# A feed-forward of weights split into high and low parts: the low parts of the output chunks move from GpSimd to VectorE

## The chip, the cores and the metric

The program runs on the 8 cores of one Trainium2 chip, four to a die. Each core computes 128 of the 1024 output tokens by itself, so there is no exchange between cores. The metric is the device time of the slowest core in microseconds (us), the median over runs.

TensorE is called PE here, VectorE DVE, ScalarE ACT and GpSimd POOL, as the profile does; SP is the engine that issues most DMAs.

## What is computed

One layer of a diffusion backbone: modulated norms, an input projection, four token mixers with gates, an output projection, and then the feed-forward, in which the change lies. Cut to that:

```python
def swiglu(h, w_ffn_in, w_ffn_out):
    a, up = jnp.split(h @ w_ffn_in, 2, axis=-1)
    return (jax.nn.silu(a) * up) @ w_ffn_out

# in reference(), SEQ = 1024, D_MODEL = 1024, D_FF = 2816
x = x + g1 * x_mix
x = x + g2 * swiglu(modulate(rmsnorm(x, g_norm2[l]), sh2, sc2), w_ffn_in[l], w_ffn_out[l])
```

All inputs are float32.

## The kernel before

**High and low parts.** A float32 product is made of three matmuls on a shorter format, `fp32r`. Each operand is cut into a high part (rounded to fp32r) and a low part (the rest); `mm3` (lines 703 to 706) adds high x high, high x low and low x high into one PSUM bank. For weights the high part is a copy on ACT (`chunk_hi`), and the low part is a subtraction, the chunk less its high part, which is written back over the chunk in place.

**Chunks and slots.** Weights come in chunks of 128 x 2048 float32 (1 MB), in the order of the list `CHUNKS`, through a ring of slots in SBUF. In the feed-forward the ring has eleven slots. SP issues the load of a chunk when the chunk that was in its slot has been read by PE, that is eleven chunks ahead. High parts have a ring of four slots of their own (`HI_SLOTS`); `hi_free` makes ACT wait until PE has read the chunk that stood there four chunks before.

**The feed-forward.** D_FF = 2816 is cut into FG = 11 groups of 256, i = 0 to 10. A group has two chunks of the input weights, ("fi", 2i) and ("fi", 2i+1), and one of the output weights, ("fo", i). PE's order is written out by hand:

```python
for i in range(FG):
    hidden(i, 0)
    if i:
        hidden_turn(i - 1)
    hidden(i, 1)
    if i:
        ffn_out(i - 1)
hidden_turn(FG - 1)
ffn_out(FG - 1)
```

- `hidden(i, kh)` is twelve matmuls on one "fi" chunk: a and up of group i, for half of the 1024 inputs.
- ACT makes silu(a) into `sg`, DVE multiplies it by up into `gh` (line 1764).
- `hidden_turn(i)` transposes `gh` into PSUM (line 602). ACT copies the high part to `gT_hi`, DVE makes the low part `gT_lo` (`turned_lo`, line 1752).
- `ffn_out(i)` is twelve matmuls of `gT_hi` and `gT_lo` with the "fo" chunk. It waits for `gT_lo`.

ACT's order in a group i (1 to 9): high part of fi 2i+2, `gT_hi` of i-1, high part of fi 2i+3, silu of i, high part of fo i. DVE's: low part of fi 2i+2, `gT_lo` of i-1, low part of fi 2i+3, `gh` of i.

**Who makes a low part** is said by `splitter(kind, i)` (line 150 on): two letters, the engine of the high part and that of the low part, a for ACT, d for DVE, p for POOL. In before "fo" chunks but the last are "ap": at the end of its program POOL goes through all chunks of `OWN_SPLIT` whose mark is "ap", waits for ACT's high part, and subtracts (line 594). DVE's low parts are made by `chunk_lo` (line 1683). `parts`, which PE calls ahead of a chunk's matmuls, waits for DVE's count `s_lod` or POOL's count `s_lop`, by the same mark.

Of the kernel before, what the change touches and what calls it, by code (L numbers as in the profile page):

```python
# [51 lines left out]
FG = FF // 256  # L52
# [100 lines left out]
def splitter(kind, i):  # L153

    if kind == "branch" and i < 4:
        return "pp"
    return "ap" if kind == "fo" and i < FG - 1 or kind in ("branch", "wo") and i % 2 else "ad"


def split_rank(kind, i, part):  # L160

    eng = splitter(kind, i)[part]
    return sum(1 for c in OWN_SPLIT[:OWN_SPLIT.index((kind, i)) + 1] if splitter(*c)[part] == eng)
# [7 lines left out]
def layer_program(nc, w, xc, xown, vec, mats, deltas, skip, filt, w4, bias, gbias, out):  # L171
    with ExitStack() as ctx:
# [123 lines left out]
        def bank(b, n=1, width=None):  # L296
            return ps[:, b * HALF:b * HALF + (width or n * HALF)]
# [159 lines left out]
        def arrived(eng, kind, i):  # L457

            if kind == "mod":
                eng.wait_ge(s_raw[SLOTS + i], 16)  # L460
                return mod_w[i]
            n = WHERE[kind, i]
            eng.wait_ge(s_raw[SLOT[n]], 16 * FILL[n])
            return raw[SLOT[n]]

        def hi_place(kind, i):
            return raw_hi[OWN_SPLIT.index((kind, i)) % HI_SLOTS]
# [6 lines left out]
        def parts(eng, kind, i):  # L474

            eng.wait_ge(s_lod if splitter(kind, i)[1] == "d" else s_lop, split_rank(kind, i, 1))
            return hi_place(kind, i), raw_lo[SLOT[WHERE[kind, i]]]
# [787 lines left out]
        def _(dve):  # L1265
# [413 lines left out]
            def chunk_lo(kind, i):  # L1679

                dve.wait_ge(s_hia, split_rank(kind, i, 0))
                place = arrived(dve, kind, i)
                tt(raw_lo[SLOT[WHERE[kind, i]]][:, :], place[:, :], hi_place(kind, i)[:, :].bitcast(F32),  # L1683
                   ALU.subtract).then_inc(s_lod, 1)
# [65 lines left out]
            def turned_lo(i):  # L1750
                dve.wait_ge(s_gT, i + 1)
                tt(gT_lo[:, i % 2, :, :], bank(2 + i % 2, width=256).rearrange("p (j t) -> p j t", j=2),
                   gT_hi[:, i % 2, :, :].bitcast(F32), ALU.subtract).then_inc(s_gTlo, 1)

            for i in range(FG):
                if 0 < i < FG - 1:
                    chunk_lo("fi", 2 * i + 2)
                if i:
                    turned_lo(i - 1)
                chunk_lo(*(("fi", 2 * i + 3) if i + 1 < FG else ("fo", i)))  # L1760
                dve.wait_ge(s_sil, i + 1)
                if i >= 2:
                    dve.wait_ge(s_gtr, i - 1)
                tt(gh[:, i % 2, :], sg[:, i % 2, :], bank(i % 2)[:, 256:512], ALU.mult).then_inc(s_gh, 1)
            turned_lo(FG - 1)
            for half in range(2):
                t = slice(half * HALF, (half + 1) * HALF)
# [180 lines left out]
```

## Time and profile before

| what | us |
|---|---|
| median of 3 runs | 619.39 |
| lowest and highest run | 619.36 and 622.83 |
| the profiled execution, its own time | 618.49 |
| span of its slowest core (core 7), first to last instruction | 616.7 |
| spans of the other cores | 604.9 to 614.7 |
| PE busy, of that span | 546.8 |
| DVE busy | 423.3 |
| ACT busy | 217.5 |
| POOL busy | 182.4 |

Everything quoted from the profile is of core 7 unless it says otherwise, and its times count from the start of the span. The profiled execution took 1.8 us more than the span of its slowest core: what lies ahead of the first and behind the last instruction. L and a number is a line of the kernel before. A matmul's row says 0.39 us, but they are pipelined: the next starts 0.23 us after it, and that spacing is what one costs.

### The profile page before, as it was taken

To read this page: it belongs to the slowest core of one execution; us is meant where nothing else is said; L and a number is where in the kernel's file an instruction comes from. 1 tells how busy PE (TensorE), PEld (TensorE's weight loads), DVE (VectorE), ACT (ScalarE), POOL (GpSimd) and SP (SyncE) were. 2 spreads that over 40 slices of the span, in tenths; PEclk is the share of its full clock that TensorE was granted. 3 is DMA by queue.
4 is the path that set the end of the run, shared out by engine and by line. 5 is a ranking of instruction groups with operands and counts; after the bars stand their busy time and mean duration, and the time that the engine had idled before them with its cause. 6 is when DMAs were issued, how large, how long until landed. Compare 5 with 4: busy or idle time off the path is not lost.

```text
span 616.7 us, 6419 instructions; the slowest of 8 cores (604.9 to 616.7 us)
## 1 busy us (share of the span) xinstructions
PE 546.8 (89%) x2456; PEld 391.0 (63%) x2456; DVE 423.3 (69%) x612; ACT 217.5 (35%) x243; POOL 182.4 (30%) x88
## 2 busy tenths in 40 slices
PE   1467999998999999989997889999997759999996
PEld 0125778765768888758886455455475647777775
DVE  4788995897549989222799478832249785677674
ACT  2534520122120030222110134434374476667661
POOL 0000325212223533000445200081259212644641
PEclk9976999998999999989999989999999888999999
DMA  8994710033020320469851699988779696999800
GB/s 231 342 339 144 244 68 1 0 136 138 0 98 39 138 68 24 181 234 326 287 185 33 203 313 345 339 317 285 255 230 346 228 359 250 317 339 341 335 0 34
DMA packets 21120, 124.74 MB, mean 202 GB/s; under 512 B 2145, under 2 KB 4321, under 8 KB 7266
## 3 DMA queue, kind: packets, MB, share of 16 engines
q1 hardware_dynamic: 19072, 119.05, 55.7%
q10 hardware_dynamic: 2018, 5.29, 3.0%
q8 instruction: 19, 0.31, 0.2%
q14 instruction: 11, 0.09, 0.0%
HBM read 123.80 MB, written 0.52 MB: 202 GB/s over the span
## 4 chain that ended last, share of the span: by engine, by line
PE 60%; DVE 21%; DMA 8%; issue 5%; ACT 4%; SPq 1%; DVEq 0%; ACTq 0%
PE ps L704 11%; PE ps L706 10%; PE ps L705 10%; PE ps L775 9%; DMA mod_w<-in_w 4%; PE ps L822 4%; ACT raw_hi L1046 3%; DVE raw_lo L1683 3%; DVE mrg L1702 2%; PE ps L624 2%; PE ps L602 2%; DMA raw<-in_w 2%; PE ps L890 2%; PE ps L864 2%; DMA a_b<-in_bias 1%
## 5 line engine op out<-in xcount | busy, mean ns | idle before, releaser
L1683 DVE TENSOR_TENSOR raw_lo<-raw,raw_hi 128x2048 fp32r<-128x2048 f32 x27 | 76.1, 2817 | 26.4 <-ACT raw_hi L1046 26.3
L594 POOL TENSOR_TENSOR raw_lo<-raw,raw_hi 128x2048 fp32r<-128x2048 f32 x14 | 69.1, 4935 | 78.8 <-ACT raw_hi L1046 78.8
L1046 ACT ACTIVATE raw_hi<-raw 128x2048 fp32r<-128x2048 f32 x41 | 78.4, 1913 | 30.0 <-PE ps L706 30.0
L775 PE MATMUL ps<-raw,ho 128*128 128x512 f32 x144 | 67.6, 613 | 2.3 <-DMA raw<-in_w 2.3
L704 PE MATMUL ps<-h_hi,whi 128*128 128x512 f32 x128 | 55.0, 430 | 4.6 <-DVE h_lo L1375 4.6
L548 POOL TENSOR_TENSOR zero<-zero 128x1 f32<-128x1 f32 x14 | 4.6, 330 | 172.9 <-PE ps L706 172.9
L822 PEld LDWEIGHTS ps<-ho,raw 128*128 128x128 f32 x384 | 47.2, 190 | 10.0 <-issue 10.0
L822 PE MATMUL ps<-ho,raw 128*128 128x130 f32 (+1 forms) x384 | 48.0, 283 | 5.9 <-DVE x L1573 3.3
L775 PEld LDWEIGHTS ps<-raw,ho 128*128 128x128 f32 x144 | 26.8, 194 | 39.1 <-issue 34.3
L706 PE MATMUL ps<-h_hi,wlo 128*128 128x512 f32 x128 | 50.4, 394 | 0.0
L705 PE MATMUL ps<-h_lo,whi 128*128 128x512 f32 x128 | 50.4, 394 | 0.0
L704 PE MATMUL ps<-whi,h_hi 128*128 128x512 f32 x112 | 44.2, 395 | 0.4 <-DVE o L1462 0.4
L567 POOL TENSOR_TENSOR accb<-accb,pb 128x1024 f32<-128x1024 f32 x7 | 22.4, 3205 | 74.2 <-DVE pb L1585 74.2
L706 PE MATMUL ps<-whi,h_lo 128*128 128x512 f32 x112 | 43.6, 389 | 0.0
L705 PE MATMUL ps<-wlo,h_hi 128*128 128x512 f32 x112 | 43.6, 389 | 0.0
L704 PE MATMUL ps<-raw_hi,h_hi 128*128 128x512 f32 x88 | 36.2, 412 | 1.9 <-DVE h_lo L1747 1.9
L1046 ACT ACT_TABLE_LOAD x28 | 35.9, 1283 | 3.0 <-PEq L1941 1.7
L551 POOL TENSOR_TENSOR wlo<-raw,whi 128x1024 fp32r<-128x1024 f32 x14 | 36.3, 2591 | 1.2
L706 PE MATMUL ps<-raw_hi,h_lo 128*128 128x512 f32 x88 | 35.1, 399 | 0.0
L705 PE MATMUL ps<-raw_lo,h_hi 128*128 128x512 f32 x88 | 35.0, 398 | 0.0
L704 PEld LDWEIGHTS ps<-h_hi,whi 128*128 128x128 f32 x128 | 24.5, 192 | 14.3 <-issue 7.8
L1601 DVE SCALAR_TENSOR_TENSOR cfo<-cfm,v_sb,cfo 128x128 f32<-128x128 f32 x120 | 32.2, 345 | 0.1
(255 smaller groups left out, 1052.1 us busy)
## 6 DMA issues: line engine op xcount, KB each, us to landing
raw<-in_w SPq DMA_DIRECT2D x99, 1024.0 KB, 8.0
mod_w<-in_w SPq DMA_DIRECT2D x8, 1024.0 KB, 28.9
xr<-in_xc SPq DMA_DIRECT2D x8, 512.0 KB, 13.9
a_b<-in_bias ACTq DMA_DIRECT2D x8, 320.0 KB, 9.8
xr<-in_xc SPq DMA_DIRECT2D x1, 1024.0 KB, 11.4
modr<-in_gbias ACTq DMA_DIRECT2D x1, 1024.0 KB, 15.0
ho<-in_xc SPq DMA_DIRECT2D x1, 632.0 KB, 14.1
xo_t<-in_xown ACTq DMA_DIRECT2D x1, 512.0 KB, 10.5
```

The lines of the kernel that those rows point to most:

```text
L551: nc.gpsimd.tensor_tensor(wlo[:, s % 2, :], part, whi[:, s % 2, :].bitcast(F32), ALU.subtract).then_inc(s_split, 1)
L567: nc.gpsimd.tensor_tensor(accb[:, :, :], accb[:, :, :], pb[:, j % 2, :, :], ALU.add).then_inc(s_pim, 1)
L594: nc.gpsimd.tensor_tensor(raw_lo[SLOT[WHERE[kind, i]]][:, :], place[:, :], hi_place(kind, i)[:, :].bitcast(F32), ALU.subtract).then_inc(s_ ...
L602: return nc.tensor.transpose(o, x, ident)
L704: mmul(o, a_hi, b_hi, start=start, stop=False)
L705: mmul(o, a_hi, b_lo, start=False, stop=False)
L706: return mmul(o, a_lo, b_hi, start=False, stop=stop)
L775: mm = mmul(o, x[:, k0 + k, :], place[:, k * width:(k + 1) * width], start=start and k == 0, stop=stop and k == n - 1)
L822: mm = mmul(o, place[:, (KT * j + k) * P:(KT * j + k + 1) * P], ho[:, k, t0:t0 + width], start=k == 0, stop=k == KT - 1)
L1046: return nc.scalar.activation(o, i, f, **kw)
L1601: own.mark(stt(out=o, in0=x, scalar=wj, in1=o, op0=ALU.mult, op1=ALU.add))
L1683: tt(raw_lo[SLOT[WHERE[kind, i]]][:, :], place[:, :], hi_place(kind, i)[:, :].bitcast(F32), ALU.subtract).then_inc(s_lod, 1)
```

## The change

`splitter` no longer gives "fo" chunks to POOL; they are "ad" like the "fi" chunks. So POOL's last loop ends with the "wo" chunks, PE waits for `s_lod` ahead of each `ffn_out`, and DVE makes the ten low parts (fo 0 to fo 9), each right after the `gh` of the same i. The low part of fo 10 was DVE's before.

```diff
     if kind == "branch" and i < 4:
         return "pp"
-    return "ap" if kind == "fo" and i < FG - 1 or kind in ("branch", "wo") and i % 2 else "ad"
+    return "ap" if kind in ("branch", "wo") and i % 2 else "ad"
...
                 tt(gh[:, i % 2, :], sg[:, i % 2, :], bank(i % 2)[:, 256:512], ALU.mult).then_inc(s_gh, 1)
+                if i < FG - 1:
+                    chunk_lo("fo", i)
             turned_lo(FG - 1)
```

The order of instructions on DVE in the feed-forward, groups 0 to 3. `raw` is a slot of the ring, `raw_lo` the low part in the same slot, `raw_hi` the high part; L1683 is `chunk_lo`, L1752 `turned_lo`, L1764 the product `gh`:

```order
 L1683 TENSOR_TENSOR raw_lo9_96<-raw9_82,raw_hi3_104 128x2048
 L1764 TENSOR_TENSOR gh_174<-sg_173,ps 128x256
+L1683 TENSOR_TENSOR raw_lo10_97<-raw10_83,raw_hi0_101 128x2048
 L1683 TENSOR_TENSOR raw_lo6_93<-raw6_79,raw_hi1_102 128x2048
 L1752 TENSOR_TENSOR gT_lo_176<-ps,gT_hi_175 128x256
 L1683 TENSOR_TENSOR raw_lo7_94<-raw7_80,raw_hi2_103 128x2048
 L1764 TENSOR_TENSOR gh_174<-sg_173,ps 128x256
+L1683 TENSOR_TENSOR raw_lo8_95<-raw8_81,raw_hi3_104 128x2048
 L1683 TENSOR_TENSOR raw_lo1_88<-raw1_74,raw_hi0_101 128x2048
 L1752 TENSOR_TENSOR gT_lo_176<-ps,gT_hi_175 128x256
```

The added rows are the low parts of fo 0 and fo 1. Each stands between the `gh` of its group and the low part of the first "fi" chunk that comes next, and ahead of `gT_lo`.

The same on POOL, the end of its program. Slots 1 and 2 in the first two rows are those of the "wo" chunks, the others are fo 0, fo 1 and so on:

```order
 L594 TENSOR_TENSOR raw_lo1_88<-raw1_74,raw_hi1_102 128x2048
 L594 TENSOR_TENSOR raw_lo2_89<-raw2_75,raw_hi3_104 128x2048
-L594 TENSOR_TENSOR raw_lo10_97<-raw10_83,raw_hi0_101 128x2048
-L594 TENSOR_TENSOR raw_lo8_95<-raw8_81,raw_hi3_104 128x2048
-L594 TENSOR_TENSOR raw_lo2_89<-raw2_75,raw_hi2_103 128x2048
```

Ten such rows go, and nothing is left on POOL behind the "wo" chunks. PE, ACT and SP have the same instructions in the same order as before.

## Rows read from the trace of the kernel before

**Rows 1.** Busy time by stretch: PE, PEld, DVE, ACT, POOL, granted clock, DMA share, GB/s.
```profile
550.40:559.50 9.10, 8.65 (x39) 6.81 (x38) 6.51 (x5) 6.30 (x5) 4.77 (x1) 1.00 0.99 344
587.00:596.20 9.20, 8.75 (x40) 6.88 (x39) 6.60 (x5) 6.30 (x5) 4.78 (x1) 1.00 0.00 0
```

**Rows 2.** Waits of PE from 505 us: total, times, longest.
```profile
PE ps L704 <- DVE gT_lo L1752: 5.3, 10, 0.9
```

**Rows 3.** The chain of waits, 554 to 564 us: start, duration, what.
```profile
554.37 1.93 ACT raw_hi L1046
...
560.42 0.50 PE ps L704
...
563.53 1.93 ACT raw_hi L1046
```

**Rows 4.** Timelines of DVE and POOL: one group, then 592.99: start, duration.
```profile
559.95 0.41 DVE L1752 TENSOR_TENSOR gT_lo<-ps,gT_hi 128x256 fp32r<-128x256 f32 x1
560.29 2.28 DVE L1683 TENSOR_TENSOR raw_lo<-raw,raw_hi 128x2048 fp32r<-128x2048 f32 x1
562.49 0.41 DVE L1764 TENSOR_TENSOR gh<-sg,ps 128x256 f32<-128x256 f32 x1
565.49 3.71 DVE L1683 TENSOR_TENSOR raw_lo<-raw,raw_hi 128x2048 fp32r<-128x2048 f32 x1 [2.60 <-ACT raw_hi L1046]
...
562.27 4.77 POOL L594 TENSOR_TENSOR raw_lo<-raw,raw_hi 128x2048 fp32r<-128x2048 f32 x1 [4.39 <-ACT raw_hi L1046]
...
592.99 3.71 DVE L1683 TENSOR_TENSOR raw_lo<-raw,raw_hi 128x2048 fp32r<-128x2048 f32 x1 [2.60 <-ACT raw_hi L1046]
```

**Rows 5.** PE's timeline: ffn_out(8), hidden(10, 0), ffn_out(9), the last turn.
```profile
597.08 0.50 PE L704 MATMUL ps<-raw_hi,gT_hi 128*128 128x512 f32 x1 [0.45 <-DVE gT_lo L1752]
...
599.94 0.39 PE L704 MATMUL ps<-raw_hi,h_hi 128*128 128x512 f32 x1
...
605.64 0.39 PE L704 MATMUL ps<-raw_hi,gT_hi 128*128 128x512 f32 x1
...
608.36 0.38 PE L602 MATMUL ps<-m_sb,gh 128*128 128x128 f32 x2
```

**Rows 6.** Timelines of PE and ACT around one ffn_out, and two later reads.
```profile
559.58 0.39 PE L706 MATMUL ps<-raw_hi,h_lo 128*128 128x512 f32 x1
560.28 1.92 ACT L1046 ACTIVATE raw_hi<-raw 128x2048 fp32r<-128x2048 f32 x1
...
563.28 0.39 PE L704 MATMUL ps<-raw_hi,h_hi 128*128 128x512 f32 x1
...
566.42 0.38 ACT L1046 ACTIVATE gT_hi<-ps 128x256 fp32r<-128x256 f32 x1 [0.96 <-PE ps L602]
...
572.70 1.92 ACT L1046 ACTIVATE raw_hi<-raw 128x2048 fp32r<-128x2048 f32 x1 [1.34 <-PE ps L706]
...
603.37 1.91 ACT L1046 ACTIVATE raw_hi<-raw 128x2048 fp32r<-128x2048 f32 x1
```

**Rows 7.** Timelines of DVE and PE around the first ffn_out.
```profile
518.27 0.42 DVE L1764 TENSOR_TENSOR gh<-sg,ps 128x256 f32<-128x256 f32 x1 [5.24 <-ACT sg L1046]
520.07 3.31 DVE L1683 TENSOR_TENSOR raw_lo<-raw,raw_hi 128x2048 fp32r<-128x2048 f32 x1 [1.38 <-ACT raw_hi L1046]
523.31 0.41 DVE L1752 TENSOR_TENSOR gT_lo<-ps,gT_hi 128x256 fp32r<-128x256 f32 x1
...
523.77 0.50 PE L704 MATMUL ps<-raw_hi,gT_hi 128*128 128x512 f32 x1 [0.78 <-DVE gT_lo L1752]
...
526.67 0.39 PE L704 MATMUL ps<-raw_hi,h_hi 128*128 128x512 f32 x1
```

**Rows 8.** The last ten loads of raw, then what DMA moved from 540 to 580 us.
```profile
L522 SPq DMA_DIRECT2D raw<-in_w x10: 327/328/328, 550.8 to 578.3; - x10
...
DMA to landing us min/median/max: 6.7/7.9/8.9
...
DMA packets 1894, 13.82 MB, mean 346 GB/s; under 512 B 208, under 2 KB 208, under 8 KB 208
```

## The prediction

> **What bounds the kernel now.** The views were read in this order: the cores, the busy time by stretch, PE's waits, the chain of waits, then the engines' timelines over one group. Core 7 is the slowest, with a span of 616.7 us. The change touches the feed-forward alone, which on core 7 runs from about 509.5 us to the end. A group there is the work of one i: two chunks of the input weights, one chunk of the output weights, 36 matmuls in threes and two turns. In a stretch as long as a group PE is busy 8.65 of 9.10 us at full clock, DVE 6.51, ACT 6.30 and POOL 4.77 [rows 1]. So PE is nearly full, and no other engine is. What remains is one wait: ten times matmuls wait for gT_lo, 5.3 us in all [rows 2].
>
> The chain of waits shows what makes gT_lo late, and it is the same loop in each group: ACT makes the high part of the next "fi" chunk (554.37, 1.93 us), DVE makes its low part, then gT_lo (559.95, [rows 4]), then the twelve matmuls of the next ffn_out run (from 560.42), and ACT, which waits for their end, starts over at 563.53 [rows 3]. From 554.37 to 563.53 that is 9.16 us. The link that is too long is DVE's subtraction. In DVE's timeline the same instruction on the same shape takes 2.28 us at 560.29, but 3.71 us at 565.49 [rows 4]. What differs is GpSimd: its own subtraction, the low part of the "fo" chunk, runs from 562.27 to 567.04, so the DVE instruction of 565.49 meets it for 1.55 us, and is 1.43 us longer. That fits a DVE that stands still while GpSimd works on its own subtraction. The DMA queue is not what differs: in the stretch 587.0 to 596.2 nothing is moved [rows 1], and the DVE subtraction of 592.99 still takes 3.71 us [rows 4].
>
> **The change part by part.** Removed: ten subtractions on POOL (4.8 us each, i = 0 to 9). Added: ten subtractions on DVE, each right behind gh(i). PE, ACT and SP keep their instructions and their order, so no DMA is moved past anything. First, is there room on DVE? Per group it now has 6.5 us of work, of which 1.43 is the collision: 6.51 - 1.43 + 2.28 = 7.4 us. That is under PE's own time for a group, which is to be read where nothing is late: the last full group has hidden(10, 0) from 599.94, ffn_out(9) from 605.64 without a wait, and the next turn at 608.36 [rows 5]. So the two halves of hidden with a turn between them take 5.70, an undisturbed ffn_out 2.72, and a group 8.42 us.
>
> Second, does the order hold? I lay one group out from the end of hidden(i, 1) as zero, with no stall on PE. In before that point is 559.81 (the last matmul at 559.58 plus one spacing of 0.23); ACT makes silu, and its high part of fo i starts 0.47 after it and ends at 2.39 [rows 6]. DVE can start the new subtraction at 2.43 and ends it at 4.71. The added wait is thus on ACT (s_hia), and what is queued behind it on DVE is the next "fi" subtraction. That one needs ACT's high part, which waits for the end of ffn_out(i-1) at 2.72: it starts 0.25 later (563.28 to 563.53, [rows 3, 6]), at 2.97, and ends at 4.89. So DVE starts "fi" at 4.93, and the new work lies wholly in time in which DVE sat idle before (2.60 us ahead of 565.49, [rows 4]); the margin is 0.2 us. The "fi" subtraction, with no GpSimd beside it, gives way to gT_lo 2.20 us later (the spacing from 560.29 to 562.49), at 7.13. PE wants it at 8.42, and gT_lo has to start 0.47 ahead of that (559.95 to 560.42), at 7.95. It is there 0.8 us early, so the stall goes and PE has nothing to wait for. gT_lo itself waits for ACT's gT_hi, which comes 3.14 us after hidden's first matmul (563.28 to 566.42, [rows 6]), so at 5.86 to 6.24: early too. ACT's next high part comes right behind and takes 1.92, so the second "fi" subtraction starts at 8.2 and the next gh at 10.4, which is 2.0 of the next group, with its fo part at 2.43: the pattern closes. gh(i), at 2.0, is read by the turn at 5.44, and the low part of fo i, done at 4.71, by ffn_out(i) at 8.42: both in time.
>
> The sum, from the first ffn_out:
> - ffn_out(0) starts at 523.77 now. There DVE has gh(0) at 518.27, then waits 1.38 us for ACT, and collides (3.31 us at 520.07) [rows 7]. With the new piece it runs gh, 0.34 later fo (518.61; 0.34 is what a short one takes, 559.95 to 560.29), 2.20 later fi 4 (520.81; ACT's part was ready before 520.07), 2.20 later gT_lo: 523.01 in place of 523.31. Gain 0.30; the rest of this first wait (0.78 in its row) stays, with DVE's queue as the cause.
> - From ffn_out(0) to ffn_out(8) now: 597.08 - 523.77 = 73.31 us, 9.16 a group [rows 5, 7]. After: the first 2.90 + 5.70 = 8.60 (an ffn_out behind a wait takes longer: 523.77 to 526.67), then seven times 8.42 = 58.94. Gain 73.31 - 67.54 = 5.77.
> - ffn_out(8) itself is 2.86 now (597.08 to 599.94), 2.72 after: 0.14.
> - ffn_out(9) has no wait now; the last one waits for a turned tile, behind a chain through ACT that the change doesn't touch: 0.
>
> Together 6.2 us. The profiled execution took 618.49 us, 0.9 under the median of the runs shown, 619.39. So 612.3 for that execution, and 613.2 for the median. Every core runs the same feed-forward, so the slowest stays the slowest. A measurement of this kernel can tell about 1% from no change, which is 6.2 us: the forecast lies on that bound.
>
> Nothing in before shows a DVE that makes all three low parts, so its bounds come from the nearest rows. Each new subtraction costs at least 2.28 us and, if the length did not come from GpSimd, 3.71 [rows 4]. I take 2.28, as both lengths stand in one group and only GpSimd tells them apart. More than 6.7 us is not to be had, the 6.2 and the 0.5 that stays at ffn_out(0).
>
> **Rivals.** (1) DMA takes the place of the wait. A group takes three loads of 1.049 MB, now in 9.16 us (343 GB/s, with the DMA engines in use all the time, [rows 1]); at 8.42 us it asks for 374. Against it: the loads run ahead. The last ten are issued from 550.8 to 578.3 and land at most 8.9 us later [rows 8]; ACT reads the tenth from last at 572.70 and the last at 603.37 [rows 6]. The slack is thus 13.0 us for the one (550.8 + 8.9 = 559.7) and 16 for the other. If no load came any sooner than now, the needs would move up by at most 6.2 us, and 7 us would be left: then it costs nothing. Only without that slack would the rate of now set the group: 3.146 MB at 346 GB/s [rows 8] is 9.09 us, eight times 0.07 are won, and the time is 618.8, no change.
>
> The Trainium skill ("HBM Reference", section "Specifications (TRN2)") has about 358 GB/s for each core of a pair that both stream. By that rate, an estimate, three loads take 8.8 us, which would take back eight times 0.37 and give 616.2, if no load ran ahead. The trace is near that rate, with 346 GB/s over 40 us [rows 8], and shows the loads far ahead.
>
> (2) The margin of 0.2 us on DVE is gone: PE, ACT and DVE now hand each other work with none of them idle for long. The new subtraction would have to end 1.0 us late (0.2 and 0.8) before PE notices; if half of the stall then returns, 0.37 a group, it is 613.2 + 3 = 616.2.
>
> (3) Slower: DVE becomes the bound. If the 3.71 us came from anything but GpSimd and held for each of the three low parts, DVE would need 3 x 3.63 + 0.67 = 11.6 us a group (each spacing 0.08 under its duration, as with 2.20 and 2.28, and 0.67 for the two short ones), 2.4 over the 9.16 of now. Eight groups: 19 us more, 638. It decides from 2.8 us a subtraction (3 x 2.83 + 0.67 = 9.16). For it speaks that a sixth instruction is queued in a group on an engine whose lateness is PE's wait already; against it the row of 2.28 between those of 3.71.
>
> **How the numbers follow.** The forecast has 0.84. Its size is sure to some tenths, but it falls on 1% and the median of three runs can move by more, so I give 0.50 to faster by over 1% and 0.34 to within. Rival 1, if it costs, has 0.04, and rival 2 has 0.08, both within 1% (616.2 is 0.5% faster). Rival 3 has 0.04. The range goes from 611.3 (the forecast with the scatter of a run) to 616.2, rival 2.
>
> **What would show it.** Right: gT_lo is waited for twice in PE's waits, at ffn_out(0) and at the last; groups of 8.4 us; all DVE subtractions of this stage at 2.3 us; the gap before the first "fi" subtraction of a group near 0.2 us. Wrong: a DVE subtraction still at 3 us or more, PE waiting for raw or raw_hi, ACT waiting for a DMA, or a granted clock under 1.00 between 530 us and the last turn.

## The result, and the profile after

| | before | changed |
|---|---|---|
| median of the runs, us | 619.76 (4 runs) | 611.25 (4 runs) |
| lowest and highest | 619.36 and 622.83 | 610.19 and 611.61 |
| profiled execution, its own time | 618.49 | 610.19 |
| span of its slowest core | 616.7 (core 7) | 608.4 (core 5) |

The ratio is 0.9873, with a 95% interval from 0.9834 to 0.9911: faster by 1.3%. The forecast was 613.2 us and 6.2 us of gain, a ratio of 0.990, which lies in the interval; the median itself came out 2 us lower, at the lower end of the range (611.3).

In many executions, whatever the kernel, some cores run at a lower granted clock than the others and take longer, so beside the medians the text gives the mean span of all cores, over all executions of a kernel, whose mean granted clock was 0.955 or more ("span at full clock"), and for two runs that had such slower cores in every execution (medians 627.02 with the fill, 627.40 with fo 0 early) that span and the distances alone.

The slowest core is another one after the change, so the times of day in its rows are shifted; durations and distances compare. Busy time by stretch, columns as in [rows 1]:

```profile
core 5: us, PE busy (x) PEld busy (x) DVE busy (x) ACT busy (x) POOL busy (x), PEclk, DMA share, GB/s
550.40:559.50 9.10, 9.10 (x42) 7.49 (x41) 8.21 (x6) 6.98 (x6) 0.00 (x0) 1.00 1.00 331
```

PE is busy all 9.10 us, at full clock; DVE has gone from 6.5 to 8.2, POOL to nothing. PE's waits from 500 us on, as in [rows 2]:

```profile
PE ps L704 <- DVE gT_lo L1752: 1.2, 2, 0.9
```

Ten waits have become two. DVE's timeline over one group and a half, to be held against [rows 4]:

```profile
538.04 2.29 DVE L1683 TENSOR_TENSOR raw_lo<-raw,raw_hi 128x2048 fp32r<-128x2048 f32 x1 [0.53 <-ACT raw_hi L1046]
540.25 0.41 DVE L1764 TENSOR_TENSOR gh<-sg,ps 128x256 f32<-128x256 f32 x1
540.81 2.29 DVE L1683 TENSOR_TENSOR raw_lo<-raw,raw_hi 128x2048 fp32r<-128x2048 f32 x1
543.31 2.29 DVE L1683 TENSOR_TENSOR raw_lo<-raw,raw_hi 128x2048 fp32r<-128x2048 f32 x1 [0.21 <-ACT raw_hi L1046]
545.52 0.42 DVE L1752 TENSOR_TENSOR gT_lo<-ps,gT_hi 128x256 fp32r<-128x256 f32 x1
546.46 2.29 DVE L1683 TENSOR_TENSOR raw_lo<-raw,raw_hi 128x2048 fp32r<-128x2048 f32 x1 [0.52 <-ACT raw_hi L1046]
548.67 0.41 DVE L1764 TENSOR_TENSOR gh<-sg,ps 128x256 f32<-128x256 f32 x1
```

The row at 540.81 is the new one, a "fo" low part. All three subtractions of a group take 2.29 us, the one that took 3.71 among them, and from gh to gh it is 8.42 us. The gap ahead of the first "fi" subtraction is 0.21 us.

The start and the end of the feed-forward on this core, in DVE's and PE's timelines, as in [rows 7] and at the other end. The four rows of PE are the last matmul before ffn_out(0), then the first of ffn_out(0), (3) and (8):

```profile
506.19 0.69 DVE L1747 TENSOR_TENSOR h_lo<-h2T,h_hi 128x512 fp32r<-128x512 f32 x1
...
516.17 0.42 DVE L1764 TENSOR_TENSOR gh<-sg,ps 128x256 f32<-128x256 f32 x1 [5.68 <-ACT sg L1046]
...
520.91 0.42 DVE L1752 TENSOR_TENSOR gT_lo<-ps,gT_hi 128x256 fp32r<-128x256 f32 x1
...
587.66 0.42 DVE L1752 TENSOR_TENSOR gT_lo<-ps,gT_hi 128x256 fp32r<-128x256 f32 x1
...
605.18 0.69 DVE L1775 TENSOR_TENSOR x1n<-ytmp,x 128x512 f32<-128x512 f32 x1
...
520.70 0.39 PE L706 MATMUL ps<-raw_hi,h_lo 128*128 128x512 f32 x1
521.38 0.50 PE L704 MATMUL ps<-raw_hi,gT_hi 128*128 128x512 f32 x1 [0.30 <-DVE gT_lo L1752]
...
546.80 0.39 PE L704 MATMUL ps<-raw_hi,gT_hi 128*128 128x512 f32 x1
...
588.94 0.39 PE L704 MATMUL ps<-raw_hi,gT_hi 128*128 128x512 f32 x1
```

Two distances in these rows, from start to start, are the measure of all that follows, since neither the slowest core's draw nor the earlier stages are in them: from the first h_lo to the last x1n ("feed-forward"), here 98.99 us, and from the first gT_lo to the ninth ("gT_lo 0 to 8"), here 66.75. Over the eight cores of each profile:

| | feed-forward, mean of 8 cores (range) | gT_lo 0 to 8 |
|---|---|---|
| before | 104.76 (104.07 to 105.21) | 73.28 to 73.32 |
| changed | 98.52 (97.88 to 98.99) | 66.63 to 66.75 |

So the feed-forward is 6.24 us shorter in the mean; the sum said 6.2. Within one kernel the cores differ by 1.1 us, and nearly all of that lies ahead of gh(0). gT_lo 0 to 8 is 6.6 us shorter on every core alike; that is more than PE gains over these groups, as gT_lo(8) now starts 0.8 us before PE needs it.

### The profile page after: what moved, and what is told of

The parts are those of the page before. It is cut to its first block, busy times and chain, and to the rows that moved or that the text cites. A ratio compares the mean times of both kernels' runs of the same rounds, so it can differ in the third digit from the quotient of the medians.

```text
span 608.4 us, 6419 instructions; the slowest of 8 cores (597.4 to 608.4 us)
## 1 busy us (share of the span) xinstructions
PE 545.8 (90%) x2456; PEld 393.2 (65%) x2456; DVE 432.8 (71%) x622; ACT 217.3 (36%) x243; POOL 134.2 (22%) x78
## 4 chain that ended last, share of the span: by engine, by line
PE 57%; DVE 14%; DMA 2%; issue 2%; ACT 1%; DVEq 0%; ACTq 0%
PE ps L704 11%; PE ps L706 11%; PE ps L705 11%; PE ps L775 9%; PE ps L822 4%; DVE mrg L1702 2%; PE ps L602 2%; PE ps L890 2%; PE ps L864 2%; DVE raw_lo L1683 2%; DMA a_b<-in_bias 1%; PE ps L624 1%; DVE z L1569 1%; DMA raw<-in_w 1%; DVE pa L1583 1%
## 5 line engine op out<-in xcount | busy, mean ns | idle before, releaser
L1683 DVE TENSOR_TENSOR raw_lo<-raw,raw_hi 128x2048 fp32r<-128x2048 f32 x37 | 85.8, 2322 | 12.0 <-ACT raw_hi L1046 10.7
L822 PEld LDWEIGHTS ps<-ho,raw 128*128 128x128 f32 x384 | 48.7, 195 | 8.6 <-issue 8.5
L822 PE MATMUL ps<-ho,raw 128*128 128x130 f32 (+1 forms) x384 | 49.5, 288 | 4.4 <-DVE own_t L1573 2.6
L1641 DVE CUSTOM_DVE_ANT_0 a_s<-ps,a_b 128x896 f32<-128x896 f32 x8 | 8.7, 1092 | 33.0 <-issue 22.5
```

What stands on the lines that cost most here:

```text
L822: mm = mmul(o, place[:, (KT * j + k) * P:(KT * j + k + 1) * P], ho[:, k, t0:t0 + width], start=k == 0, stop=k == KT - 1)
```

## The experiments

### The change again, and before against itself

> The changed kernel once more, against before on one chip. Theory A (the change acts in the feed-forward alone, where GpSimd's subtraction no longer stands in the way of DVE's): from the first h_lo to the end 6.2 us less than before on every core, as in the first pair of profiles, and nothing before it; what the medians differ by beyond 6.2 us is the draw of the slowest core in the earlier stages, so the difference here lies between 5 and 8 us. Theory B (the change also gains some 2 us ahead of the feed-forward): again near 8 us or more, with the slowest core entering the feed-forward earlier than in before.

> The kernel before against itself: ratio 1 within its interval. It tells how far the slowest core's entry into the feed-forward moves from run to run. If the change does nothing ahead of the feed-forward, its spans less 104.8 us and those of the changed kernel less 98.5 us lie in the same range.

The change again: median 611.64 us against 618.43 of before, ratio 0.9871 (0.9844 to 0.9898). Feed-forward on its eight cores 97.89 to 98.97 us, gT_lo 0 to 8 66.64 to 66.74. Before against itself: ratio 1.0017 (0.9977 to 1.0057), feed-forward 104.06 to 105.20.

| kernel | span at full clock, us | cores counted |
|---|---|---|
| before, four sets of runs | 608.8, 608.5, 608.5, 608.6 | 154, 100, 104, 54 |
| changed, two sets | 602.9, 602.2 | 32, 50 |

With their counts the two sets of the changed kernel average 602.5, 6.1 us under before; on the one chip that ran both it is 608.8 against 602.2, 6.6. The cores of one set scatter by 4.5 us, so such a mean is sure to some 0.6 us. A distance in the stage just ahead, from the first `mrg` of the branches (line 1698) to the first h_lo, says it more sharply: 51.35 us in the mean of the eight cores of before, 51.28 and 51.36 in the two profiles of the changed kernel. So the change gains nothing there, and theory B falls. In the twelve runs of before with all cores at full clock the median is 617.15, in the five of the changed kernel 610.15: 7.0. The last 0.8 may be the draw of the largest of eight cores in few runs; within the changed kernel's profiled execution the eight spans go from 597.4 to 608.4 us.

### Half the dose: only odd "fo" parts go to DVE

```diff
-    return "ap" if kind in ("branch", "wo") and i % 2 else "ad"
+    return "ap" if kind == "fo" and i < FG - 1 and i % 2 == 0 or kind in ("branch", "wo") and i % 2 else "ad"
...
-                if i < FG - 1:
+                if i < FG - 1 and i % 2:
                     chunk_lo("fo", i)
```

> Only the low parts of fo 1, 3, 5, 7 and 9 go to DVE; those of the even ones stay on GpSimd. Theory A: each wait stands alone, since each ffn_out is late only by the collision just ahead of it: groups alternate between 8.4 and 9.2 us, the waits at ffn_out(1), (3), (5) and (7) go, 4 x 0.74 = 3.0 us of the 6.2 are won, about 616.5. Rival (DVE's total work or the loop as a whole sets the group): no alternation, and either all of the 6.2 us is won or none.

Measured: median 616.59, ratio 0.9973 (0.9949 to 0.9997); feed-forward 103.50 to 104.59, gT_lo 0 to 8 72.7. That is 0.7 us less than before in the feed-forward (mean 104.08), not 3.0 or more. The expectation was wrong, and it is the most useful miss of the study. Nor did the rival's come: the waits alternate, and neither all of the 6.2 us nor none was won. DVE's timeline, two groups on core 0:

```profile
529.91 0.41 DVE L1752 TENSOR_TENSOR gT_lo<-ps,gT_hi 128x256 fp32r<-128x256 f32 x1
...
537.65 0.42 DVE L1752 TENSOR_TENSOR gT_lo<-ps,gT_hi 128x256 fp32r<-128x256 f32 x1
...
543.85 4.30 DVE L1683 TENSOR_TENSOR raw_lo<-raw,raw_hi 128x2048 fp32r<-128x2048 f32 x1 [2.63 <-ACT raw_hi L1046]
548.08 0.41 DVE L1752 TENSOR_TENSOR gT_lo<-ps,gT_hi 128x256 fp32r<-128x256 f32 x1
```

and GpSimd's, with PE's matmuls that waited:

```profile
541.39 4.61 POOL L594 TENSOR_TENSOR raw_lo<-raw,raw_hi 128x2048 fp32r<-128x2048 f32 x1 [13.55 <-ACT raw_hi L1046]
...
530.38 0.50 PE L704 MATMUL ps<-raw_hi,gT_hi 128*128 128x512 f32 x1 [1.05 <-DVE gT_lo L1752]
548.54 0.50 PE L704 MATMUL ps<-raw_hi,gT_hi 128*128 128x512 f32 x1 [1.04 <-DVE gT_lo L1752]
```

Every second ffn_out goes without a wait, as meant, but the next waits 1.04 us where it waited 0.45 before, and two groups take 18.16 us, against 2 x 9.16 = 18.33. The "fi" subtraction that meets GpSimd comes earlier now, since PE lost no time just before, so it meets it for 2.15 us (543.85 to 546.00) and takes 4.30. What sets its end is GpSimd's end, not DVE's start.

From this a new theory (C). In before's rows, the end of hidden(i, 1) at 559.81 releases ACT (silu, then the high part of fo i, done at 562.20), that releases GpSimd (562.27 to 567.04, [rows 4]), GpSimd's end lets DVE's "fi" subtraction run its 2.2 us, then comes gT_lo, and ffn_out(i) starts one group after 560.42, at 569.58: 9.77 us after 559.81. And hidden(i, 1) itself ends 8.5 us after ffn_out(i-2) has started (2.8 for it and 5.7 for hidden). So in before ffn_out(i) starts 18.3 us after ffn_out(i-2): a loop over two groups, through GpSimd, and half of it is the 9.16 us of before. In the half dose the loop is 18.16 us, as GpSimd's own row is 4.61 there and 4.77 in before, where it starts 0.3 us ahead of the end of a DVE subtraction.

### Every third "fo" part stays on GpSimd

The same edit with `i % 3 == 0` in the rule and `i % 3` at `chunk_lo`.

> The low parts of fo 0, 3, 6 and 9 stay on GpSimd, the other six go to DVE. Theory C, formed on the half dose: the binding chain runs from the end of hidden(i, 1) over ACT's high part of fo i, GpSimd's subtraction, the held-up fi subtraction and gT_lo to ffn_out(i), 9.8 us, and hidden(i, 1) follows ffn_out(i-2), so each fo i left on GpSimd only asks that ffn_out(i) starts 18.2 us after ffn_out(i-2). With every third one left, fo 3 and fo 6 each cost 1.36 us of waiting plus 0.14: from gT_lo(0) to gT_lo(8) 69.7 us (66.7 with none left, 72.7 with every second, 73.3 with all). Rival (each collision costs its own 0.74 us): 68.2 us.

Measured: median 629.75, span at full clock 604.7 (18 cores); gT_lo 0 to 8 69.32 to 69.41 on all eight cores, feed-forward 100.96 to 101.87. Theory C said 69.7, the rival 68.2. PE waited for gT_lo on core 0 four times, 3.9 us in all; two of the four, at ffn_out(0) and ffn_out(3):

```profile
511.84 0.50 PE L704 MATMUL ps<-raw_hi,gT_hi 128*128 128x512 f32 x1 [0.86 <-DVE gT_lo L1752]
538.44 0.50 PE L704 MATMUL ps<-raw_hi,gT_hi 128*128 128x512 f32 x1 [1.03 <-DVE gT_lo L1752]
```

With all, every second, every third and none of the parts on GpSimd the distance is 73.3, 72.7, 69.4 and 66.7 us. The collisions that bear on this distance (fo 1 to fo 8) are 8, 4, 2 and 0, and they cost 6.6, 6.0, 2.7 and 0: not in step, so there is no price per collision. Theory C was made on the half dose (72.7) and tells it no more than it was told; the every-third run is its test, and it is 0.3 off there where the rival is 1.2 off.

### GpSimd made to work without use

The changed kernel, with work for GpSimd that nobody reads. First a subtraction that reads SBUF:

```diff
+        spare = at("spare", 156, [P, CH])
...
+            for i in range(FG - 1):
+                pool.wait_ge(s_hia, split_rank("fo", i, 0))
+                if i == 0:
+                    nc.gpsimd.memset(spare[:, :], 0.0).then_inc(s_pool, 1)
+                pool.wait_ge(s_pool, i + 1)
+                nc.gpsimd.tensor_tensor(spare[:, :], spare[:, :], spare[:, :], ALU.subtract).then_inc(s_pool, 1)
```

> The changed kernel, with GpSimd made to work again without use: at each fo chunk 0 to 9 it subtracts a spare tile of 128x2048 from itself, released by the same signal as before. Theory A (a GpSimd subtraction that reads SBUF holds up DVE's subtractions): DVE's subtraction next to it takes 4 us or more, gT_lo is late again by more than in before, since DVE has three subtractions now; a group about 10.3 us, the time about 628. Rival (the long DVE subtractions came from something else, such as the GpSimd and DVE halves of one hand-over): DVE stays at 2.3 us and the time at 611.

Then the same with a fill in its place, which writes SBUF and reads nothing:

```diff
-                nc.gpsimd.tensor_tensor(spare[:, :], spare[:, :], spare[:, :], ALU.subtract).then_inc(s_pool, 1)
+                nc.gpsimd.memset(spare[:, :], 0.0).then_inc(s_pool, 1)
```

> As the run in which GpSimd works without use, but it only fills the spare tile of 128x2048 with zeros, reading nothing, ten times at the same signals. Theory A, in the form that the two engines clash over reading SBUF: DVE's subtractions stay at 2.3 us, groups at 8.4 us, no difference from the changed kernel. Rival (any work of GpSimd on SBUF holds DVE up): the DVE subtraction beside it is longer by up to the length of GpSimd's fill, and the group is longer than 8.4 us.

With the subtraction: median 631.10, ratio 1.019 (1.0157 to 1.0223), span at full clock 621.2, groups of 10.34 us where 10.3 was expected. DVE and GpSimd on core 2:

```profile
538.71 7.56 DVE L1690 TENSOR_TENSOR raw_lo<-raw,raw_hi 128x2048 fp32r<-128x2048 f32 x2
546.19 0.41 DVE L1759 TENSOR_TENSOR gT_lo<-ps,gT_hi 128x256 fp32r<-128x256 f32 x1
...
536.73 5.19 POOL L602 TENSOR_TENSOR spare<-spare 128x2048 f32<-128x2048 f32 x1 [5.15 <-ACT raw_hi L1053]
```

Two subtractions merged in one row take 7.56 us in place of 4.5. That is 3.1 us more, and from 538.71 to GpSimd's end at 541.92 it is 3.2. With the fill, the same core at a like place:

```profile
547.20 2.29 DVE L1690 TENSOR_TENSOR raw_lo<-raw,raw_hi 128x2048 fp32r<-128x2048 f32 x1
...
547.22 1.81 POOL L602 MEMSET spare<- 128x2048 f32 x1 [6.60 <-ACT raw_hi L1053]
```

The fill lies wholly beside the DVE subtraction, and that takes its 2.29 us. gT_lo 0 to 8 is 66.64 to 66.73 and the span at full clock 602.2 (18 cores), as in the changed kernel.

The Trainium skill ("SBUF — State Buffer", section "Who interferes with whom") states that a DVE instruction with two SBUF inputs contends with a GpSimd instruction that reads SBUF, and not with one that only writes it, and calls the ports that the two share an exclusive lock. Both runs agree, with 3.1 us more beside the subtraction and none beside the fill. By that lock the DVE instruction of [rows 4] would take, an estimate, the 1.55 us up to GpSimd's end and then 2.28, 3.83 in all, and the row has 3.71.

### gT_lo first, all else as before

```diff
             for i in range(FG):
-                if 0 < i < FG - 1:
-                    chunk_lo("fi", 2 * i + 2)
                 if i:
                     turned_lo(i - 1)
+                if 0 < i < FG - 1:
+                    chunk_lo("fi", 2 * i + 2)
```

> The kernel before with one edit: DVE makes gT_lo of the group ahead of the low part of the first fi chunk, not behind it; the fo low parts stay on GpSimd. Theory A (what hurt was only that gT_lo stood behind the subtraction that collides): gT_lo starts right behind ACT's gT_hi, the fi subtraction starts after GpSimd has ended and takes 2.3 us, PE has no wait at ffn_out(0) to (9), groups of 8.4 us, 6.9 us less than before: about 612.5. Rival (the gain needs GpSimd out of the way): the fi subtraction still collides and the next hidden or gh is late, group 8.8 us or more, gain under 4 us.

Measured: median 618.67, ratio 0.9974 (0.9940 to 1.0008), but at full clock the span is 603.9 (70 cores), 4.7 us less than before, and the two runs with all cores at full clock had 613.83 and 613.86, where before has 617.15. Feed-forward 99.5 to 100.6 on the six cores at full clock, against 98.5 of the changed kernel. So the new order alone brings some three quarters of the gain. That lies between what the two theories said. On core 2 the groups begin at 8.4 us and then grow to 8.8:

```profile
506.46 0.42 DVE L1752 TENSOR_TENSOR gT_lo<-ps,gT_hi 128x256 fp32r<-128x256 f32 x1 [1.96 <-ACT gT_hi L1046]
506.80 4.60 DVE L1683 TENSOR_TENSOR raw_lo<-raw,raw_hi 128x2048 fp32r<-128x2048 f32 x2
...
540.50 6.26 DVE L1683 TENSOR_TENSOR raw_lo<-raw,raw_hi 128x2048 fp32r<-128x2048 f32 x2
546.69 0.41 DVE L1764 TENSOR_TENSOR gh<-sg,ps 128x256 f32<-128x256 f32 x1
...
551.39 0.47 PE L704 MATMUL ps<-raw_hi,gT_hi 128*128 128x512 f32 x1 [0.15 <-POOL raw_lo L594]
```

```profile
502.43 4.61 POOL L594 TENSOR_TENSOR raw_lo<-raw,raw_hi 128x2048 fp32r<-128x2048 f32 x1 [20.04 <-ACT raw_hi L1046]
...
544.76 6.49 POOL L594 TENSOR_TENSOR raw_lo<-raw,raw_hi 128x2048 fp32r<-128x2048 f32 x1 [2.34 <-ACT raw_hi L1046]
```

The pair of "fi" subtractions grows from 4.60 to 6.26 us and GpSimd's from 4.61 to 6.49: each now holds up the other, group by group a little more, until PE waits for GpSimd's part itself (551.39, where 551.25 is GpSimd's end). gT_lo at 506.46 lies wholly within GpSimd's subtraction of 502.43 to 507.04 and takes its usual 0.42 us; of its two inputs one is in PSUM. The order takes gT_lo out of the queue behind the collision, the collision stays and moves to the next thing in line.

### The first wait, and GpSimd idle from the branches on

The changed kernel with the low part of fo 0 made ahead of gh(0):

```diff
+                if i == 0:
+                    chunk_lo("fo", 0)
                 dve.wait_ge(s_sil, i + 1)
...
-                if i < FG - 1:
+                if 0 < i < FG - 1:
                     chunk_lo("fo", i)
```

> The changed kernel with the low part of fo 0 made ahead of gh(0), where DVE waits for ACT, and not behind it. Theory: the first wait was DVE's queue; gT_lo(0) starts 0.7 us earlier, PE's wait at ffn_out(0) goes, 0.65 us less than the changed kernel from the first h_lo to the end, too little for the medians to show. Rival: gh(0) is made late by it and hidden_turn(0) waits instead, no gain.

The wait at ffn_out(0) is gone on all eight cores, one is left (the last), and the feed-forward is 97.04 to 98.14, mean 97.6, which is 0.7 and 0.9 less than in the two profiles of the changed kernel (means 98.34 and 98.52), where 0.65 was expected. On core 1 DVE makes fo 0 in its idle time, and gh(0) follows at once:

```profile
503.68 2.29 DVE L1683 TENSOR_TENSOR raw_lo<-raw,raw_hi 128x2048 fp32r<-128x2048 f32 x1 [3.47 <-ACT raw_hi L1046]
505.89 0.41 DVE L1766 TENSOR_TENSOR gh<-sg,ps 128x256 f32<-128x256 f32 x1
```

The span at full clock, 601.6 (26 cores), is 0.9 under the changed kernel's, within its scatter.

Then, with that edit, the low parts of branch 5 and 7 and wo 1 and 3 go to DVE as well, each after the chunk ahead of it in the order:

```diff
-    return "ap" if kind in ("branch", "wo") and i % 2 else "ad"
+    return "ad"
...
-                if n == 3:
-                    chunk_lo("branch", 6)
-                if n == 5:
-                    chunk_lo("wo", 0)
+                if n in (2, 3, 4):
+                    chunk_lo("branch", n + 3)
+                if n in (5, 6):
+                    chunk_lo("wo", n - 5)
...
             chunk_lo("wo", 2)
+            chunk_lo("wo", 3)
             chunk_lo("fi", 0)
```

> The same, and besides the low parts of branch chunks 5 and 7 and of wo 1 and 3 go from GpSimd to DVE as well. In the profile of before three sums mrg of 128x512 take 4.2 to 4.3 us beside GpSimd and 0.69 us elsewhere, and the fi subtraction at 493.69 takes 4.36. Theory A: these four collisions go (3 x 3.6 + 2.1 = 12.9 us of DVE time) and four subtractions of 2.28 come (9.1 us), on a DVE that is nearly full there: 4 to 6 us less than the changed kernel, about 606. Rival (DVE is the bound there in any case, or PE then waits for the parts that come later): within 1 us of the changed kernel or slower.

> The version without GpSimd from the branches on, once more: cores at full clock have a mean span 5 us below that of the changed kernel (602.4), about 597, and runs without a throttled die lie at 602 to 607, against 617 of before. If the earlier runs were a draw, it is above 600.

Span at full clock 596.9 (30 cores), and in the second set of runs 596.7 (34): 5.7 us less than the changed kernel, 11.8 less than before. The four runs with all cores at full clock took 602.16, 604.95, 605.15 and 605.95. The ratio of the first set is 0.9793 (0.9704 to 0.9882). First the timelines of DVE, GpSimd and PE in before, from the first `mrg` to the first h_lo, then DVE's in this kernel (core 5 of the second set):

```profile
457.05 0.69 DVE L1698 TENSOR_TENSOR mrg<-ps,gates 128x512 f32<-128x512 f32 x1 [0.48 <-PE ps L706]
...
463.63 4.18 DVE L1702 TENSOR_TENSOR mrg<-mrg,ytmp 128x512 f32<-128x512 f32 x1
467.85 0.69 DVE L1701 TENSOR_TENSOR ytmp<-ps,gates 128x512 f32<-128x512 f32 x1
468.58 4.25 DVE L1702 TENSOR_TENSOR mrg<-mrg,ytmp 128x512 f32<-128x512 f32 x1
...
508.74 0.69 DVE L1747 TENSOR_TENSOR h_lo<-h2T,h_hi 128x512 fp32r<-128x512 f32 x1
...
462.62 4.64 POOL L594 TENSOR_TENSOR raw_lo<-raw,raw_hi 128x2048 fp32r<-128x2048 f32 x1 [6.85 <-ACT raw_hi L1046]
467.68 4.60 POOL L594 TENSOR_TENSOR raw_lo<-raw,raw_hi 128x2048 fp32r<-128x2048 f32 x1 [0.42 <-ACT raw_hi L1046]
...
475.30 0.47 PE L704 MATMUL ps<-raw_hi,z_hi 128*128 128x512 f32 x1 [4.27 <-DVE raw_lo L1683]
```

```profile
444.63 0.69 DVE L1698 TENSOR_TENSOR mrg<-ps,gates 128x512 f32<-128x512 f32 x1 [0.27 <-PE ps L706]
...
454.15 0.68 DVE L1701 TENSOR_TENSOR ytmp<-ps,gates 128x512 f32<-128x512 f32 x1
454.87 0.69 DVE L1702 TENSOR_TENSOR mrg<-mrg,ytmp 128x512 f32<-128x512 f32 x1
455.60 2.29 DVE L1683 TENSOR_TENSOR raw_lo<-raw,raw_hi 128x2048 fp32r<-128x2048 f32 x1
...
490.43 0.69 DVE L1748 TENSOR_TENSOR h_lo<-h2T,h_hi 128x512 fp32r<-128x512 f32 x1
```

A sum of 0.69 us had cost 4.2, since GpSimd's subtraction had started 1 us ahead of it and ran to 467.26; DVE's sum ended at 467.81. The product `ytmp` of 467.85, which has one input in PSUM, started just after GpSimd's next subtraction (467.68) and took its usual 0.69 us; the sum behind it, with both inputs in SBUF, took 4.25. PE then waited 4.27 us for the DVE part behind these sums (475.30). In this kernel DVE has 2.29 us more of its own work for each part that it took over, and is sooner done all the same. From the first `mrg` to the first h_lo it is 51.35 us in the mean of before's eight cores, and 45.96 and 46.08 in the two profiles of this kernel: 5.3 us less, so most of what it gains lies in this stretch. This version beats both kernels.

## Why the prediction was right, and where not

- **The collision.** Right, and shown from two sides: with GpSimd idle all DVE subtractions are 2.29 us, with GpSimd made to read SBUF again they are held up again, with a fill they are not.
- **PE's own time for a group, 8.42 us.** Right: 8.42 from gh to gh, PE busy throughout.
- **DVE's order holds.** Right to the margin: 0.2 us forecast ahead of the first "fi" subtraction, 0.21 measured; gT_lo in its place (it starts at 545.52 and PE takes it up at 546.80, so with the 0.47 us that it needs it is 0.8 us early, as forecast), gh and the fo part in time. Rival 2 didn't occur.
- **The first wait.** Right: it stays, with DVE's queue as the cause, and 0.5 us of it were to be left. The rows have 0.50 to 0.57 us on six of the eight cores; on cores 4 and 5 it is 0.24 and 0.30.
- **The sum.** 6.2 forecast, 6.24 measured in the feed-forward, and its terms hold one by one on all eight cores: from gh(0) to gT_lo(0) 5.04 us became 4.74 (0.30 forecast), from ffn_out(0) to ffn_out(8) 73.31 became 67.44 to 67.56 (67.54 forecast), from ffn_out(8) to ffn_out(9) 8.55 became 8.41 to 8.43 (0.14 forecast).
- **From the sum to the median.** The median of the runs moved by 8.5. The step that missed is the last one, "so 613.2 for the median": it took the two sets of runs to be the same draw, and the slowest core to stay the slowest, where core 5 took the place of core 7. The repeat moved the median by 6.8 and the spans at full clock by 6.1, and nothing changed in the stage ahead of the feed-forward; that the other 2.3 us of the 8.5 are the draw of few runs is argued, not shown.
- **What bounds the kernel now.** Here a step was wrong. I read the chain as a loop over one group, from ffn_out's end over ACT's "fi" part and DVE's subtraction to the next ffn_out, in which 1.43 us of collision are a length of DVE's. By that each collision costs its own 0.74 us. The half dose (0.7 us in place of 3.0) and every third part (69.4, not 68.2) spoke against it and for a loop over two groups that runs through GpSimd's end. The profile's chain showed the shorter path because it puts a wait down to semaphores, and there is none between GpSimd and DVE: DVE's subtraction looked busy while it stood still. The forecast came right all the same, since it took its size from PE's own 8.42 us, and taking all ten away leaves neither loop. By the same reading a change that leaves some of the ten on GpSimd is forecast wrong, as the half dose was.
- **Rival 1, DMA.** The loads did get slower in landing. The last ten on core 5:

```profile
L522 SPq DMA_DIRECT2D raw<-in_w x10: 327/328/328, 547.0 to 572.3; - x10
...
DMA to landing us min/median/max: 10.9/11.8/12.5
```

against 6.7, 7.9 and 8.9 in [rows 8], but nobody waited for them: no wait of ACT or PE for a DMA is in the waits of this stage. The slack paid for it nearly in full, as the prediction's worst case had it (7 us left). Among the last ten loads the least time from landing to ACT's read is 7.2 us on core 5, where before has 12.7 on core 7 (6.4 to 8.1 on the eight cores, against 12.3 to 13.0). A feed-forward more than twice as long would have used it up, an estimate from the 5.5 us lost here and the 12.7 to begin with, and then rival 1 would have decided.
- **Rival 3.** Refuted for the change. A DVE that is the bound is what the useless GpSimd subtraction brings about (631 us), but there it is GpSimd that makes its subtractions long.
- **Not forecast:** that the same collision, in the branches ahead, was worth nearly as much again (5.3 us). It stood in the profile as DVE rows of 4.2 us for a sum of 0.69.

## What to carry to other kernels

Group an engine's rows by shape, and where one shape has two durations, look at what the other engines do in the long ones: in these traces a DVE instruction with two SBUF inputs (the subtraction, 2.28 us to 3.71; the sum, 0.69 us to 4.2) stands still while GpSimd's subtraction reads SBUF, and one with an input in PSUM does not, and a subtraction given to GpSimd "for free" can cost the path more than it costs on DVE. Such a stall has no semaphore, so the chain of waits runs past it and names the wrong loop; change the dose (half, a third) before you believe a price per event. And take the difference in a distance that lies within the changed stage on every core, before you read anything into a median of slowest cores.

## What was not expected of the hardware

A GpSimd fill of 128x2048 float32 (1.81 us), which only writes SBUF, cost a DVE subtraction beside it nothing (2.29 us), and a GpSimd subtraction of the same shape cost it all the time up to its end. The hold-up goes both ways: in the run with gT_lo first GpSimd's own subtraction went from 4.61 to 6.49 us when DVE's two lay across its start.
